# A two-layer hybrid backbone on eight cores: the order of feature blocks, weight loads and squares rewritten

### Which function is being tuned?

```python
def _layer(x, mod, norm_g, w_in, q_g, k_g, conv_w, conv_b, pool_w, pool_scale, w_out,
           angs, ctx_k, ctx_v):
    shift, scl, gate = jnp.split(mod, 3, axis=-1)
    xn = _rmsnorm(x, norm_g) * (1 + scl) + shift
    proj = xn @ w_in
    q, k, v, z_a, h_c, b_c, c_c, z_c, u_p, z_p = jnp.split(proj, SPLIT_IDX, axis=-1)
    q = _rmsnorm(q.reshape(B, n, N_HEADS, HEAD_DIM), q_g)
    k = _rmsnorm(k.reshape(B, n, N_KV_HEADS, HEAD_DIM), k_g)
    ...  # sample tokens: q and k rotated by angs, the cached keys and values appended
    attn = _attend(q, k_all, v_all) * jax.nn.silu(z_a)
    conv = b_c * _short_conv(c_c * h_c, conv_w, conv_b) * jax.nn.silu(z_c)
    pool = _pool_mix(u_p, pool_w, pool_scale) * jax.nn.silu(z_p)
    out = jnp.concatenate([attn, conv, pool], axis=-1) @ w_out
    return x + gate * out, k, v
```

### Which lines change?

Seven things are moved or rewritten:

- Projection of a group: zp1 and zp0 now come before the rotation of query block 3 (`QC` 3), u1 after the transposes of block 2, zp0 no longer behind the last transposes; VectorE's pooled difference of half 1 comes behind h1 instead of h0.
- The halo units (`XH`, `H`) leave the projection and stand at the start of the stage.
- Rope rows of all four key groups of layer 0 are loaded first of all, each to its own place; those of K1[2] get a place of their own too.
- Layer 1: `W3` stands behind the norm of the first key group instead of ahead of it; the keys begin at item 46 instead of 42.
- Squares of K1[0] at the start of the stage (`S`) instead of with its norm; squares and norm of P1 behind the keys and into the next stage.
- A half of a modulation block waits for all four pieces first and then issues the four matmuls back to back.
- SP waits for the feature block of the weights (`d_wiF`) instead of the gate block before pieces of n=4.

```diff
--- before.py
+++ after.py
@@ -80,25 +80,27 @@
     return [("Y", t)] + [("N", t, kp) for kp in range(4)] + ([("XE", t)] if t[0] == "K" else [])
 
 
-def key_phase(groups, behind, early=(), whole=False):
+def key_phase(groups, behind=None, early=(), whole=False):
 
 
     u = []
     for i, t in enumerate(groups):
         after = (list(groups) + [behind])[i + 1]
-        u += [("Y", after)] + ([("KX", t)] if whole else []) + [("KV", t, 0), ("KV", t, 1)] + ([("KT", groups[i - 1])] if i else [])
-        u += [("S", x) for x in early[i:i + 1]] + norm_units(after)[1:] + [("RM", t), ("KC", t)]
-        u += [("RL", x) for x in list(groups)[i + 1:i + 2] if i]
+        u += [("Y", after)] if after else []
+        u += ([("KX", t)] if whole else []) + [("KV", t, 0), ("KV", t, 1)] + ([("KT", groups[i - 1])] if i else [])
+        u += [("S", x) for x in early[i:i + 1]] + (norm_units(after)[1:] if after else []) + [("RM", t), ("KC", t)]
     return u
 
 
+def halo_units(t):
+    return [("XH", t), ("H", t)]
+
+
 def proj_units(t, keys=()):
-    s = t[0] == "S"
-    u = [("XH", t)] if s else []
-    u += [("Q", t, 0), ("Z", t, 0)] + ([("H", t), ("RM", t)] if s else []) + [("Q", t, 1)] + list(keys)
+    u = [("Q", t, 0), ("Z", t, 0)] + ([("RM", t)] if t[0] == "S" else []) + [("Q", t, 1)] + list(keys)
     u += [("QC", t, 0), ("Z", t, 1), ("Z", t, 2), ("QC", t, 1), ("QT", t, 0), ("Q", t, 2), ("Z", t, 3), ("QT", t, 1), ("Q", t, 3)]
-    u += [("QC", t, 2), ("f", t, "u1"), ("QC", t, 3), ("f", t, "zp1"), ("QT", t, 2)]
-    u += [("f", t, "u0"), ("QT", t, 3)] + [("f", t, x) for x in ("zp0", "h0", "c0", "h1", "c1")] + [("PO", t, 1)]
+    u += [("QC", t, 2), ("f", t, "zp1"), ("f", t, "zp0"), ("QC", t, 3), ("QT", t, 2), ("f", t, "u1"), ("QT", t, 3)]
+    u += [("f", t, x) for x in ("u0", "h0", "c0", "h1", "c1")] + [("PO", t, 1)]
     u += [("f", t, x) for x in ("zc0", "b0")] + [("PO", t, 0)] + [("f", t, x) for x in ("zc1", "b1")]
     return u
 
@@ -165,19 +167,22 @@
     (None, [("S", K0[0]), ("W3", 0), ("S", K0[1])] + mod_units(0, (0, 1, 2, 3)) + norm_units(K0[0])
      + key_phase(K0, P0, (K0[2], K0[3], P0), True) + [("RL", S0[0]), ("KX", P0), ("KV", P0, 0), ("KV", P0, 1), ("KT", K0[3]),
                                                       ("KC", P0), ("CK", 0)] + proj_units(P0, [("KT", P0)])),
-    (P0, norm_units(S0[0]) + proj_units(S0[0])[0:4]),
-    (None, mod_units(0, (4, 5)) + [("AT", P0, 3)] + proj_units(S0[0])[4:]),
-    (S0[0], out_units(P0) + [("by", 20), ("RL", S0[1])] + norm_units(S0[1]) + proj_units(S0[1])),
-    (S0[1], [("Y", S0[2]), ("AT", S0[0], 3)] + out_units(S0[0]) + [("by", 20), ("RL", S0[2])] + norm_units(S0[2])[1:] + proj_units(S0[2])),
-    (S0[2], [("Y", S0[3]), ("AT", S0[1], 3)] + out_units(S0[1]) + [("by", 20), ("RL", S0[3])] + norm_units(S0[3])[1:] + proj_units(S0[3])),
-    (S0[3], [("W1",), ("AT", S0[2], 3)] + mixed_units(out_units(S0[2]), mod_units(1, range(6))) + [("RL", K1[0]), ("RL", K1[1]), ("by", 20)]
-     + mod_units(1, range(6))[5:] + [("W3", 1), ("by", 42)]
-     + norm_units(K1[0]) + [("S", K1[1]), ("CK", 1)] + key_phase(K1[0:3], P1, (K1[2], P1))),
-    (None, [("AT", S0[3], 3)] + out_units(S0[3]) + [("W2",), ("KT", K1[2]), ("RL", K1[3]), ("RL", S1[0]), ("KX", P1), ("KV", P1, 0), ("KV", P1, 1),
-                                                    ("S", K1[3]), ("KC", P1)] + proj_units(P1, [("KT", P1)])),
+    (P0, halo_units(S0[0]) + norm_units(S0[0]) + proj_units(S0[0])[0:2]),
+    (None, mod_units(0, (4, 5)) + [("AT", P0, 3)] + proj_units(S0[0])[2:]),
+    (S0[0], halo_units(S0[1]) + out_units(P0) + [("by", 20), ("RL", S0[1])] + norm_units(S0[1]) + proj_units(S0[1])),
+    (S0[1], halo_units(S0[2]) + [("Y", S0[2]), ("AT", S0[0], 3)] + out_units(S0[0]) + [("by", 20), ("RL", S0[2])]
+     + norm_units(S0[2])[1:] + proj_units(S0[2])),
+    (S0[2], halo_units(S0[3]) + [("Y", S0[3]), ("AT", S0[1], 3)] + out_units(S0[1]) + [("by", 20), ("RL", S0[3])]
+     + norm_units(S0[3])[1:] + proj_units(S0[3])),
+    (S0[3], [("W1",), ("S", K1[0]), ("AT", S0[2], 3)] + mixed_units(out_units(S0[2]), mod_units(1, range(6))) + [("by", 20), ("RL", K1[0]), ("RL", K1[1]), ("RL", K1[2])]
+     + mod_units(1, range(6))[5:] + [("by", 46)]
+     + norm_units(K1[0]) + [("W3", 1), ("S", K1[1]), ("CK", 1)] + key_phase(K1[0:3], None, (K1[2],)) + [("S", P1)]),
+    (None, [("Y", P1), ("AT", S0[3], 3), ("N", P1, 0), ("N", P1, 1)] + out_units(S0[3]) + [("N", P1, 2), ("N", P1, 3)]
+     + [("W2",), ("KT", K1[2]), ("RL", K1[3]), ("RL", S1[0]), ("KX", P1), ("KV", P1, 0), ("KV", P1, 1),
+        ("S", K1[3]), ("KC", P1)] + proj_units(P1, [("KT", P1)])),
     (P1, norm_units(K1[3]) + [("KV", K1[3], 0), ("KV", K1[3], 1)]),
-    (None, [("RM", K1[3]), ("KC", K1[3]), ("AT", P1, 3)] + proj_units(S1[0], [("KT", K1[3])])),
-    (S1[0], [("Y", S1[1])] + out_units(P1, True) + [("by", 20), ("RL", S1[1])] + norm_units(S1[1])[1:] + proj_units(S1[1])),
+    (None, [("RM", K1[3]), ("KC", K1[3]), ("AT", P1, 3)] + halo_units(S1[0]) + proj_units(S1[0], [("KT", K1[3])])),
+    (S1[0], halo_units(S1[1]) + [("Y", S1[1])] + out_units(P1, True) + [("by", 20), ("RL", S1[1])] + norm_units(S1[1])[1:] + proj_units(S1[1])),
     (S1[1], [("AT", S1[0], 3)] + out_units(S1[0], True) + [("by", 20)]),
     (None, [("AT", S1[1], 3)] + out_units(S1[1], True)),
 ]
@@ -307,15 +312,15 @@
 
         def rope(t):
 
-            par, h = (1, K0.index(t) % 2) if t in K0 else (1, K1.index(t) % 2) if t in K1[0:3] else (0, 0) if t == K1[3] \
+            if t == K1[2]:
+                return R3[:, 0, :].rearrange("p (i c) -> p i c", i=4)
+            par, h = (K0.index(t) // 2, K0.index(t) % 2) if t in K0 else (1, K1.index(t) % 2) if t in K1[0:3] else (0, 0) if t == K1[3] \
                 else (PARITY[t], int(t == S1[0]))
             return mixf[:, par, 2 * h:2 * h + 2, :].rearrange("p a b -> p (a b)").bitcast(F32).rearrange("p (i c) -> p i c", i=4)
 
         def rope_free(t):
-            if t in K0[2:]:
-                return [("dve_qr", K0[K0.index(t) - 2], "k")]
             if t == K1[2]:
-                return [("dve_qr", K1[0], "k")]
+                return [("pool_acc", S0[2], 3, 1)]
             if t == S0[0]:
                 return [("dve_qr", K0[2], "k")]
             s = {K1[0]: S0[2], K1[1]: S0[2], K1[3]: S0[3], S1[0]: S0[3]}.get(t)
...
@@ -464,8 +469,9 @@
                 if kk == 0 and n in (0, 4):
                     e.wait_ge(*at("dve_scs"))
                 for g in range(4):
+                    e.wait_ge(*at("d_wp%d" % (4 * kk + g), l, n))
+                for g in range(4):
                     k = 4 * kk + g
-                    e.wait_ge(*at("d_wp%d" % k, l, n))
                     mm = first(e.matmul(banks[b][32 * g:32 * g + 32, :], lhsT=scs32[:, k, :], rhs=wpiece(l, k),
                                         start=(kk == 0), stop=(kk == 1), skip_group_check=True))
                 mm.then_inc(*up("pe_ma", l, n, kk))
...
@@ -787,22 +793,18 @@
                     q = STATS.index((t, i)) if (t, i) in STATS else 0
                     if t[1] == 0 and q >= 2:
                         wait(("act_ms",) + STATS[q - 2])
-                    if t[1] == 1 and q and STATS[q - 1][0][1] == 1:
+                    if t[1] == 1 and (t, i) != (K1[0], 0):
                         wait(("act_ms",) + STATS[q - 1])
                     e.activation(out=junk[i], in_=rows_of(t, i), func=AF.Square, scale=1.0 / 32.0,
                                  accum_out=m[:, i:i + 1]).then_inc(*up("act_ms", t, i))
 
             def early_stats(t):
 
-                if t[1] == 1:
+                if t == K1[0]:
+                    wait(*r2_free(("MA", 1, 0, 0)))
+                elif t[1] == 1:
                     wait(("dve_yb", K1[0], 3))
-                stats(t, [late[:, 5000:6024] if t[1] else pt[:, i % 2, :] for i in range(4)])
-
-            def late_stats(t):
-
-                if t == K1[0]:
-                    wait(*r1_free("Y", t))
-                    stats(t, [ybf[:, i, :] for i in range(4)])
+                stats(t, [R2[:, 2048:3072] if t == K1[0] else late[:, 5000:6024] if t[1] else pt[:, i % 2, :] for i in range(4)])
 
             def normed(t, kp):
                 l, v = t[1], int(t[0] == "P")
...
@@ -1251,7 +1251,7 @@
                     halo(u[1])
                 elif kind == "f":
                     feature(u[1], u[2])
-                    if u[2] == "h0":
+                    if u[2] == "h1":
                         left(u[1], 1, "pool_w", (ub1, wc1, wd1), *((1, 512) if u[1][0] == "S" else (2, 256)))
                 elif kind == "PO":
                     pooled(u[1], u[2])
...
@@ -1527,10 +1527,10 @@
             e.wait_ge(*at("pool_half"))
             e.dma_start(out=identb[:], in_=ident_d).then_inc(*up("d_ident"))
             e.dma_start(out=pwb[:], in_=pwm_d).then_inc(*up("d_pwm"))
+            for t in K0:
+                rope_load(t)
+            gains_in(0)
             weights_in(0, ("K", KO, ZAO))
-            rope_load(K0[0])
```

(4 more changed lines are left out.)

16 lines of the change are left out of this document (7 added, 9 removed).

### What does the profiler show before the change?

One profiled execution on the slowest core, in us unless ns is written; L12 is line 12 of the kernel. 1 busy time (PEld: TensorE's weight loads), 2 busy tenths in 40 slices (PEclk: granted clock), 3 DMA queues, 4 the chain that ended last, 5 costly groups with the idle time before them and its releaser, 6 DMA issues.

```text
span 1265.5 us, 20895 instructions; the slowest of 8 cores (1258.3 to 1265.5 us)
## 1 busy us (share of the span) xinstructions
PE 940.8 (74%) x7891; PEld 491.9 (39%) x7996; DVE 519.0 (41%) x955; ACT 637.2 (50%) x800; POOL 354.5 (28%) x405
## 2 busy tenths in 40 slices
PE   4662877698868886798688865677877797688775
PEld 1252533244434443454343323454343344344332
DVE  0253773553444344424441101434766634352213
ACT  0263331146756775677474425681342177467881
POOL 1152421512330333033312201225504343403104
PEclk9776988798988998999899976788988898899897
DMA  9997002823000000000006792200500002000101
...
DMA packets 41059, 73.49 MB, mean 58 GB/s; under 512 B 8896, under 2 KB 17344, under 8 KB 40960
## 3 DMA queue, kind: packets, MB, share of 16 engines
...
q0 software_dynamic: 13600, 20.09, 10.9%
...
## 4 chain that ended last, share of the span: by engine, by line
PE 49%; DVE 12%; DMA 11%; ACT 10%; issue 10%; POOL 7%; DVEq 1%; SPq 0%; POOLq 0%; ACTq 0%
PE pp L638 9%; PE pp L601 8%; PE pp L706 8%; PE pp L733 7%; ACT pt L936 6%; DMA R<-w_ada 4%; PE pp L553 4%; PE pp L574 3%; PE pp L469 3%; DMA mixf<-rows 2%; DMA wo<-w_ada 2%; PE pp L489 2%; DVE R L990 2%; PE pp L530 2%; POOL R L1420 1%
## 5 line engine op out<-in xcount | busy, mean ns | idle before, releaser
L936 ACT ACTIVATE pt<-pp 128x1024 bf16<-128x1024 f32 x448 | 453.1, 1023 | 281.9 <-PE pp L706 258.7
L601 PE MATMUL pp<-xn,wi 128*128 128x512 bf16 x732 | 195.9, 400 | 49.8 <-DVE R L1147 33.8
L733 PEld LDWEIGHTS pp<-V,pt 128*128 128x128 bf16 x2368 | 115.1, 101 | 88.9 <-issue 24.3
L733 PE MATMUL pp<-V,pt 128*128 128x65 bf16 x2368 | 127.5, 198 | 15.9 <-DVE R L1284 8.8
L1458 POOL TENSOR_TENSOR xb<-R,xb 128x512 f32<-128x512 f32 x56 | 71.0, 1269 | 196.0 <-DVE R L1214 196.0
L601 PEld LDWEIGHTS pp<-xn,wi 128*128 128x128 bf16 x768 | 67.5, 101 | 140.8 <-issue 35.0
L706 PE MATMUL pp<-qg,KT 64*128 64x512 bf16 x576 | 117.4, 407 | 0.1
L1214 DVE TENSOR_TENSOR R<-pp,gbc 128x512 f32<-128x512 f32 x64 | 44.0, 690 | 129.0 <-PE pp L638 127.4
L489 PE MATMUL pp<-identb,R 128*128 128x128 bf16 x480 | 48.1, 273 | 47.7 <-DVE R L990 33.6
L1451 POOL TENSOR_TENSOR mixf<-R 128x512 bf16<-128x512 f32 (+1 forms) x16 | 18.5, 1155 | 226.9 <-DVE R L1177 215.0
L638 PE MATMUL pp<-wo,mix 128*128 128x512 bf16 x235 | 70.3, 400 | 13.9 <-DVE mix L1205 11.7
...
## 6 DMA issues: line engine op xcount, KB each, us to landing
wo<-w_ada SPq DMA_DIRECT2D x48, 256.0 KB, 7.6
...
wi<-w_in POOLq DMA_DIRECT2D x2, 3072.0 KB, 65.7
qg<-w_ada SPq DMA_DIRECT2D x24, 256.0 KB, 8.9
R<-w_ada SPq DMA_DIRECT2D x24, 256.0 KB, 9.5
wi<-w_in POOLq DMA_DIRECT2D x4, 1024.0 KB, 32.0
...
mixf<-rows POOLq DMA_DIRECT2D x14, 256.0 KB, 8.7
```

The costliest lines, as they stand in the source:

```text
L601: mm = first(e.matmul(banks[b], lhsT=wi[:, k, FEATS[name]:FEATS[name] + 128], rhs=xn[:, k, :], start=(k == 0), stop=(k == 7)))
L733: mm = e.matmul(banks[4 + ab][:, 66 * i:66 * i + 65], lhsT=pt[:, idx % NPT, ab * 512 + i * 128:ab * 512 + (i + 1) * 128], rhs=V[:, vt, ab, ...
L936: e.activation(out=pt[:, idx % NPT, :], in_=pp[:, st * 512:(st + 2) * 512], func=AF.Exp, scale=0.125)._wait_ge(*at("st", a, idx)).then_inc ...
```

### What were the times without the change?

| | us |
|---|---|
| median of 3 runs (lowest, highest) | 1274.49 (1273.33, 1274.9) |
| the profiled execution | 1267.1 |
| its span, slowest core (core 4) | 1265.5 |
| spans of the eight cores | 1258.3 to 1265.5 |
| mean granted TensorE clock of the cores | 0.879 to 0.891 |
| TensorE busy in matmuls | 940.8 (74%) |
| ScalarE, VectorE, GpSimd busy | 637.2, 519.0, 354.5 |

### What was expected?

No engine was full; TensorE was nearest, busy 106 of 131 us in an attention stage, otherwise standing still. Terms −14 + 4 − 4 − 38 − 34 − 13 = −99 took 1267.1 to 1168, plus 7.4: 1176 us, range 1152 to 1214.

### Did it help?

The edit saved 6.9% of the run time.

The changed kernel takes 1189.29 us (median of 4 runs, 1179.66 to 1207.11) against 1273.95 for the kernel before in the same comparison (1273.33 to 1274.9): a ratio of 0.931, 95% interval 0.9252 to 0.9367. The forecast was 1176 in a range of 1152 to 1214. So the gain is 84.7 us where 98 were forecast. One of the four runs had one die at a lower clock; runs like it are left out of ratios and mean spans.

The account below looks back on a forecast made before the run.

Parts of the forecast that it names:

- A: Start of the kernel: rope rows loaded ahead remove GpSimd's wait, −16, two more loads cost +2; net −14 us.
- B: Two prompt projections: VectorE's pooled difference moves later and the pooled matmul waits for it, +2 us each, +4 together.
- C: First sample projection of either layer, outside attention: shorter query transpose wait against later pooled matmul and halo wait; together −4 us.
- the wait for four pieces: Modulation: waiting for all four pieces before their matmuls was put at nothing, −1 to +1 us a block.
- D: Four attention stages with a projection: TensorE's stall behind VectorE's gate product goes, −9.5 us each, −38 in all.
- E: Layer 1's modulation: with the layer's weights issued later, pieces land faster and three blocks take 22.5 us; −34 us.
- F: Second half of the fourth attention stage and switch to the prompt projection: moved squares and transposes, net −13 us.
- R4: Rival: layer 1's weights, issued 37 us later, come too late for the prompt projection; 1280 us and more, chance 0.03.
- F's switch: From fourth attention to prompt projection: squares behind the last exponential delay output matmuls, +6 us, and half the transposes follow, +3.
- R3: Rival: modulation's four strips ran one by one before, so bursts save 1.5 us per half block, −37; 1139 us, chance 0.02.

### Why the prediction came out as it did

- **A, rope rows (−14), with the first prompt projection (B, +2): −12; measured −6.7 (177.6 to 170.9).** The wait at L1401 in the start is gone, so the −16 was a real wait. The term "+2 for two more loads ahead" was too small: the order of the loads alone is 4.2. B's +2 was too small as well.
- **B and the same term in C (+2 each and 2 to 3.6 each): too small.** The pooled difference behind h1 costs 6.6, 3.8, 4.6 and 2.9 us, 17.9 in the four projections outside attention where I had about 10. TensorE's waits at the pooled matmul are 14.1 us of it, 0.2 before. The rest I take to be the units behind it, which are late as well; no run shows that.
- **C, first projections of samples: −4 forecast for both; measured +1.1 and +1.8.** In layer 1 the halo product's wait of 3 us is there, 3.80. The feature order gives back 2.5 and 2.8, the pooled difference takes 3.8 and 2.9, and in layer 0 the wait for four pieces, put at nothing, 3.4.
- **D, −38: the four stages went from 519.9 to 482.2 us together, −37.7.** Undone, +39.8 in the same stages. The stall did not come back elsewhere: VectorE's longest wait at L1089 is 2.7 us.
- **E, −34, and the part of F inside the stage, −22: −56 together; measured −49.8 by the medians of the cores (192.2 to 142.4), −37.7 on core 7, the slowest after.** The weights' place is worth 26.4. The term that was mis-sized is the three blocks n=3 to 5, 22.5 in the sum: they take 29.2 where they took 57.2, so 9.7 a block and not 7 to 8. They take 27.1 with pieces one by one. "The wait for four pieces at nothing" failed as well: its rows were read rightly and the matmuls do end together, but undoing the wait gives 9.5 ± 2.1. And the prediction looked for late weights (R4) and never asked what would now be issued together: gate rows, cached keys and weights within 10 us, where 12 us had lain between the first two. The wait for the cached keys grew from 3.8 to between 6.3 and 10.5 us a core. Taking it out gained 2.4 ± 1.8, so most of it is covered on an average core.
- **The gap behind the fourth attention: F's switch, +9, with the second prompt projection, +2, is +11; measured +11.3 (69.3 to 80.6).** The sum is met by two errors. The pooled difference has 4.6 of it, which leaves 6.7 for the switch. And the reason given for the switch, squares behind the last exponential, was wrong: it is the third keys' rotation and the prompt's rows in series on VectorE.

None of the rivals came: D gave its full size, pieces landed in 4.6 to 6.4 us (medians of the cores), and the weights were in time. R3 is out by its own rows: eight matmuls take 1.07 us with and without the wait for four pieces. By the stretches of the two profiles the sum fell short by 5 us in the start, 7 in C and 6 in the fourth stage, and the rest cancels; by the mean span the change gave 85.8 of 99. That the total lies inside the range is in part the width of the range: D carries it, and three smaller terms missed on the same side.
